# Attention in a two-layer backbone step: when the last tile of a half is awaited, and where the low weights are split

### What is the reference?

```python
q = (rms_norm(q_down, lw["g_q_norm"]) @ lw["w_q_up"]).reshape(b, l, MLA_HEADS, QK_NOPE + ROPE_DIM)
...
kv = jnp.einsum("bkr,rhd->bkhd", ckv, w_kv_up.reshape(KV_LORA, MLA_HEADS, QK_NOPE + V_DIM))
k_nope, v = kv[..., :QK_NOPE], kv[..., QK_NOPE:]
...
s = (jnp.einsum("bqhd,bkhd->bhqk", qn, k_nope)
     + jnp.einsum("bqhr,bkr->bhqk", qp, kpe))
pr = jax.nn.softmax(s.astype(jnp.float32) * ATTN_SCALE, axis=-1).astype(v.dtype)
return jnp.einsum("bhqk,bkhd->bqhd", pr, v)
```

### What does the change do?

VectorE subtracts the low weights of the tile two ahead before it awaits ScalarE's eviction and reports its own tile as taken, in every `take` but that of the rotary tiles, where only the output part comes between. TensorE awaits tile 6 alone before the first transposes (`turn(0)`), and tile 7 at head 2, ahead of the first output. VectorE takes tile 7 after head 1 is normalised and head 2's maxima are done. The high and low parts of half 0's last output move into the eviction of half 1's tile 1. The arithmetic is the same.

```diff
--- before.py
+++ after.py
@@ -681,6 +681,9 @@
                 if h + 2 < HALF:
                     scores(h + 2)
                 if h == 0:
+                    pe.wait_ge(taken.sem, taken.at(L, t0 + 7 + AHEAD))
+                    pe.wait_ge(v_ready.sem, v_ready.at(L, 2 * half + 1))
+                if h == 2:
                     pe.wait_ge(taken.sem, taken.at(L, t0 + 8 + AHEAD))
                     pe.wait_ge(v_ready.sem, v_ready.at(L, 2 * half + 2))
                 if h == HALF - 2:
@@ -948,6 +951,8 @@
                 t = STAGES[f"heads{half}"][0] + i
                 b = head_bank(half, t)
                 refill(L, t, t // RING, t % RING)
+                if half and i == 1:
+                    o_hi(L, HALF // 2 - 1)
                 if i in (0, 2):
                     act.activation(q_t[0:64, 2 * i:2 * i + 4:2, :], ps[0:64, b:b + 2, 0:T], ACT.Copy).then_inc(q_even.sem, 1)
                 elif i in (1, 3):
@@ -1001,7 +1006,8 @@
                     o_hi(L, base // 2 + h // 2 - 1)
             if half == 0:
                 evict(1, 1)
-            o_hi(L, base // 2 + HALF // 2 - 1)
+            else:
+                o_hi(L, base // 2 + HALF // 2 - 1)
 
         def o_hi(L, b):
 
@@ -1199,12 +1205,18 @@
 
         def attention_dve(L, dve, link, split, tick_taken, half):
             t0 = STAGES[f"heads{half}"][0]
+            def o_lo(b):
+                dve.wait_ge(y_hi_made.sem, y_hi_made.at(L, DB + b + 1))
+                dve.tensor_tensor(y_lo[:, b, :], ps[:, 6 + b % 2, 0:T], y_hi[:, b, :].bitcast(F32), ALU.subtract)\
+                   .then_inc(y_lo_made.sem, 1)
+
             def take(half, i):
                 t = STAGES[f"heads{half}"][0] + i
                 b = head_bank(half, t)
                 dve.wait_ge(used.sem, used.at(L, t + 1))
                 if i in (0, 2):
                     dve.tensor_copy(q_t[0:64, 2 * i + 1:2 * i + 4:2, :], ps[64:128, b:b + 2, 0:T]).then_inc(q_odd.sem, 1)
+                    split(L, t, t // RING, t % RING)
                     dve.wait_ge(q_even.sem, q_even.at(L, 2 * half + i // 2 + 1))
                     dve.wait_ge(q_odd.sem, q_odd.at(L, 2 * half + i // 2 + 1))
                     tick_taken()
@@ -1218,25 +1230,20 @@
                     dve.wait_ge(q_rot.sem, q_rot.at(L, 3 * g + 2))
                     tick_taken()
                     dve.tensor_tensor(rot[:, 0, :], rot[:, 0, :], rot[:, 1, :], ALU.add).then_inc(q_rot.sem, 1)
+                    if half and i == 1:
+                        o_lo(HALF // 2 - 1)
+                    split(L, t, t // RING, t % RING)
                 elif i < 6:
                     n = 4 * (i - 4)
                     dve.tensor_copy(k_t[0:64, n + 1:n + 4:2, :], ps[64:128, b:b + 2, :]).then_inc(k_odd.sem, 1)
+                    split(L, t, t // RING, t % RING)
                     dve.wait_ge(k_even.sem, k_even.at(L, 2 * half + i - 3))
                     dve.wait_ge(k_odd.sem, k_odd.at(L, 2 * half + i - 3))
                     tick_taken()
                 else:
+                    split(L, t, t // RING, t % RING)
                     dve.wait_ge(v_ready.sem, v_ready.at(L, 2 * half + i - 5))
                     tick_taken()
-                split(L, t, t // RING, t % RING)
-
-            for i in range(2 * half, 7):
-                take(half, i)
-            base = half * HALF
-
-            def o_lo(b):
-                dve.wait_ge(y_hi_made.sem, y_hi_made.at(L, DB + b + 1))
-                dve.tensor_tensor(y_lo[:, b, :], ps[:, 6 + b % 2, 0:T], y_hi[:, b, :].bitcast(F32), ALU.subtract)\
-                   .then_inc(y_lo_made.sem, 1)
 
             def maxima(h):
                 dve.wait_ge(scored.sem, scored.at(L, base + h + 1))
@@ -1256,15 +1263,19 @@
                 queries = p[:, CTX:PROB].rearrange("p (i n) -> p i n", i=2)
                 dve.tensor_tensor(queries, queries, spread(share[h % 2][:, 1:3], T), ALU.mult).then_inc(evened.sem, 1)
 
+            base = half * HALF
+            for i in range(2 * half, 7):
+                take(half, i)
             maxima(0)
             maxima(1)
             even(0)
-            take(half, 7)
             for h in range(HALF):
-                if h:
-                    even(h)
+                if h != 1:
+                    even(max(h, 1))
                 if h + 2 < HALF:
                     maxima(h + 2)
+                if h == 0:
+                    take(half, 7)
                 if h >= 4 and h % 2 == 0:
                     o_lo(base // 2 + h // 2 - 2)
             if half == 0:
@@ -1272,7 +1283,8 @@
             o_lo(base // 2 + HALF // 2 - 2)
             if half == 0:
                 take(1, 1)
-            o_lo(base // 2 + HALF // 2 - 1)
+            else:
+                o_lo(base // 2 + HALF // 2 - 1)
 
         block = ctx.enter_context(nc.Block())
```

### What does the profiler show before the change?

One profiled execution on the slowest core, in us unless ns is written; L12 is line 12 of the kernel. 1 busy time (PEld: TensorE's weight loads), 2 busy tenths in 40 slices (PEclk: granted clock), 3 DMA queues, 4 the chain that ended last, 5 costly groups with the idle time before them and its releaser, 6 DMA issues.

```text
span 1931.2 us, 29044 instructions
## 1 busy us (share of the span) xinstructions
PE 1802.9 (93%) x10840; PEld 1621.1 (84%) x10840; DVE 1058.0 (55%) x1691; ACT 877.9 (45%) x1533; POOL 38.0 (2%) x62
## 2 busy tenths in 40 slices
PE   3997999989999999999989889998999999999996
PEld 2985898769988889999979668977899997999995
DVE  1658655664333366564566577466542334656555
ACT  3544544663343363433365366266533335444343
POOL 1000000000000000000000000000000000000000
PEclk9999999999999999999999999999999999999998
DMA  7430334114346364333343212332232642333332
GB/s 315 143 110 12 115 117 136 56 61 138 121 159 256 110 239 142 125 124 110 120 150 110 87 58 99 131 109 77 75 130 88 261 186 77 121 124 126 127 124 87
DMA packets 56890, 244.10 MB, mean 126 GB/s; under 512 B 6432, under 2 KB 6512, under 8 KB 53072
## 3 DMA queue, kind: packets, MB, share of 16 engines
q1 hardware_dynamic: 49824, 181.43, 27.7%
q0 software_dynamic: 6960, 61.21, 8.1%
HBM read 238.64 MB, written 3.96 MB: 126 GB/s over the span
## 4 chain that ended last, share of the span: by engine, by line
PE 77%; DVE 12%; ACT 7%; issue 3%; DMA 1%; DVEq 0%; POOL 0%; SPq 0%; ACTq 0%; POOLq 0%
PE ps L1399 21%; PE ps L1400 21%; PE ps L1401 21%; DVE w_lo L2002 2%; PE ps L1477 2%; ACT w_hi L1710 2%; PE ps L643 1%; PE ps L672 1%; ACT region L940 1%; PE ps L706 1%; PE ps L658 1%; PE ps L580 1%; DVE region L1187 1%; PE ps L1525 1%; PE ps L715 1%
## 5 line engine op out<-in xcount | busy, mean ns | idle before, releaser
L1710 ACT ACTIVATE w_hi<-raw 128x1024 fp32r<-128x1024 f32 x344 | 363.6, 1057 | 654.2 <-PE ps L1401 653.4
L1399 PE MATMUL ps<-h_hi,w_hi 128*128 128x384 f32 x1632 | 560.1, 343 | 7.7 <-DVE h_lo L2006 4.8
L2002 DVE TENSOR_TENSOR w_lo<-raw,w_hi 128x1024 fp32r<-128x1024 f32 x280 | 348.7, 1246 | 396.8 <-ACT w_hi L1710 355.3
L1400 PE MATMUL ps<-h_lo,w_hi 128*128 128x384 f32 x1632 | 551.8, 338 | 0.0
L1401 PE MATMUL ps<-h_hi,w_lo 128*128 128x384 f32 x1632 | 551.7, 338 | 0.0
L1399 PEld LDWEIGHTS ps<-h_hi,w_hi 128*128 128x128 f32 x1632 | 307.8, 189 | 21.2 <-issue 11.6
L1400 PEld LDWEIGHTS ps<-h_lo,w_hi 128*128 128x128 f32 x1632 | 307.8, 189 | 2.4 <-issue 0.5
L1401 PEld LDWEIGHTS ps<-h_hi,w_lo 128*128 128x128 f32 x1632 | 307.5, 188 | 0.0
L1399 PE MATMUL ps<-in_hi,w_hi 128*128 128x384 f32 (+1 forms) x512 | 177.2, 346 | 7.4 <-DVE w_lo L2002 3.9
L1401 PE MATMUL ps<-in_hi,w_lo 128*128 128x384 f32 (+1 forms) x512 | 174.0, 340 | 0.0
L1400 PE MATMUL ps<-in_lo,w_hi 128*128 128x384 f32 (+1 forms) x512 | 174.0, 340 | 0.0
(11 more groups left out here) (267 smaller groups left out, 1924.3 us busy)
## 6 DMA issues: line engine op xcount, KB each, us to landing
raw<-in_weights SPq DMA_DIRECT2D x346, 512.0 KB, 3.5
region<-in_ada POOLq DMA_DIRECT2D x16, 2048.0 KB, 9.6
mix<-in_ada POOLq DMA_DIRECT2D x2, 1536.0 KB, 27.4
wide<-in_ada POOLq DMA_DIRECT2D x2, 1536.0 KB, 7.0
region<-in_ada POOLq DMA_DIRECT2D x2, 1536.0 KB, 7.3
region<-in_ada POOLq DMA_DIRECT2D x2, 1024.0 KB, 19.2
wide<-in_ada POOLq DMA_DIRECT2D x2, 1024.0 KB, 22.7
region<-in_state POOLq DMA_DIRECT2D x2, 1024.0 KB, 5.7
```

Of the source, the lines that this page charges most:

```text
L1399: pe.matmul(out, ah, bh, start=start, stop=False)
L1400: pe.matmul(out, ah, bl, start=False, stop=False)
L1710: act.activation(w_hi[:, j % AHEAD, :], raw[:, nxt, :], ACT.Copy).then_inc(hi_made.sem, 1)
L2002: dve.tensor_tensor(w_lo[:, j % AHEAD, :], raw[:, (j + AHEAD) % RING, :], w_hi[:, j % AHEAD, :].bitcast(F32), ALU.subtract).then_inc(lo_ma ...
```

### How fast was the old version?

| | before |
|---|---|
| time, median of 2 runs | 1926.51 us (1926.23 to 1926.79) |
| profiled execution: its time, its span | 1933.27 us, 1931.2 us |
| mean granted TensorE clock | 0.982 |
| TensorE matmul busy | 1802.9 us (93%) |
| VectorE busy | 1058.0 us (55%) |
| ScalarE busy | 877.9 us (45%) |
| instructions | 29044 |

### What did the forecast say?

TensorE, busy 93% of the span, was taken as the bound. Waits of 8.9 us a layer less 1.5 returning give 7.4 net, 14.8 in two layers; with 1.7 from the clock, 16.5 off 1926.5: 1910 us, range 1903 to 1919.

### Did it help?

Run time went down by 1.2%.

| | before | after |
|---|---|---|
| time, median of 2 runs | 1926.51 us (1926.23 to 1926.79) | 1903.85 us (1902.71 to 1904.98) |
| ratio, 95% interval | | 0.9877 (0.9849 to 0.9905) |
| profiled execution: its time, its span | 1933.27 us, 1931.2 us | 1902.71 us, 1900.9 us |
| mean granted clock | 0.982 | 0.989 |
| TensorE matmul busy | 1802.9 us | 1784.4 us |

The kernel is 22.7 us (1.2%) faster; 16.5 us had been forecast. The profiled execution of before was a long one, 6.8 us above the median of its timed runs, so the two spans differ by more (30.3 us) than the times do. Its mean clock, 0.982, is also near the lowest that this kernel showed (0.981 to 0.991 in 35 other executions), so it may hold more stretches of low clock than a usual one.

What follows compares the result with a forecast made beforehand.

Steps and rivals of the forecast that it cites:

- the low weights were late by order alone: First layer's attention: splitting before the awaited key eviction starts the split 1.1 us sooner; 2.8 of 3.5 us go.
- the wait of 1.5 us for the low part of half 0's output: Between the halves: the last output leaves the queue before the rotary copies, so 1.5 us go in a layer.
- the first heads of each half would give 7.9 us in all: First heads: waits of 3.4 and 1.2 us a layer go, about 1.5 us come back; 1.7 us from the clock.
- the wait for exponentials that should have gone: Before the third head's scores: swapping tile 6's order starts the first maxima about 1 us earlier, removing 1.2 us.
- 3.4 us a layer would go because the first transposes no longer await tile 7's eviction: Before each half's first transposes: without that await, and with tile 7's split behind the next head's maxima, 3.4 us go.
- TensorE's work per head (3.3 us) is longer than VectorE's (3.0 us): In attention's heads: the reason for holding it unlikely that VectorE becomes the limit; about 3.3 us against 3.0.
- a quarter of the clock's cost would be saved: Behind attention's idle time the clock falls four times; with the gap gone perhaps a quarter is saved, 1.7 us.
- four times 1.7 us: Cost of the clock's falls to 0.57 for 4 us behind idle time: some 1.7 us each, four times.
- VectorE might become the limit of the heads and give 1930 us: Rival in attention: tile 7's later split and extra maxima bring all waits back, longer clock falls; 1930 us, held unlikely.

### Why the direction was right and the gain too small

The forecast was 1910 us, a gain of 16.5 us, within a range of 1903 to 1919. The measured gain is 22.7 us (1903.85 us, ratio 0.9877, 0.9849 to 0.9905), which is the fast edge of that range: the ratio alone gives 1902.8 us of 1926.5. The main cause of the gain is the order of VectorE's queue in attention. Two moves in it carry nearly all: subtracting the low weights before ScalarE's eviction is awaited (alone 1914.1 us, 12.6 us less), and taking tile 7 only after head 1 is normalised and head 2's maxima are done, with TensorE awaiting it later (alone 1915.0 us, 11.7 us less). They overlap: at full clock a half's first heads, from the first scores to the first output, take 17.3 us in the old order, 15.6 with either move alone and 14.6 with both; with the second left out of the whole change the time was 1911.2 us. The third part, the last output of half 0 read earlier, took 1924.3 us alone (ratio 0.9983, 0.9961 to 1.0005), a gain that is not resolved.

**That the low weights were late by order alone: right.** In the trace of before they were split 1.1 us after the high ones were there. I forecast 2.8 of 3.5 us of waiting to go in each layer; 2.7 us went (0.8 is left). With the wait of 1.5 us for the low part of half 0's output, which went, these two terms were 4.3 us in a layer; the stretches that hold them, the tiles of half 0 and the end of half 0 with the tiles of half 1, became 9.4 us shorter in two layers against 8.6 forecast.

**That the first heads of each half would give 7.9 us in all (2.3 us of waits in each of four halves, 1.5 us a layer coming back, 1.7 us in all from the clock): this step failed.** They gave 13.6 us. The waits that came back were sized a little low, 0.57 and 0.49 us in each half against 0.75; the first of them is the wait for exponentials that should have gone and only moved, from head 2's scores to head 4's. What I left out is a wait that the trace of before doesn't show. In the old order VectorE stood still for 2.1 us until tile 7 was evicted, then made that tile's split, then took head 2's maxima, and only then normalised head 1, so the second transposes could not start sooner than that, whatever came first. At full clock the old order has 1.70 us of waiting before the first transposes and 1.27 us before the second, and the stretch takes 17.32 us; that was seen at a place where the clock happened not to fall. With three products that nobody reads added in the first gap the 1.27 us and the 17.32 us were the same. In the trace of before the clock was at half there, the same transposes and scores took 1.49 and 2.65 us instead of 0.82 and 1.68, and they filled the 1.27 us. The new order takes 14.6 us: 2.7 us less, four times, 10.9 us, where I had 6.2 us without the clock. Of these 4.7 us the unseen wait is 5.1 (1.27, four times), less 1.2 that came back beyond the forecast; 0.8 us are not accounted for. The clock gave another 2.7 us where I had 1.7.

**That 3.4 us a layer would go because the first transposes no longer await tile 7's eviction: wrong as a reason.** I named VectorE's later split beside it, but not that the gain hangs on it. With TensorE's wait alone moved and VectorE's order left, the kernel took 1932.8 us against 1927.9, ratio 1.0023 (0.9999 to 1.0046); the wait stood before the second transposes instead, 3.19 us long. With both sides moved the kernel took 1915.0 us; VectorE's side alone was not run. My argument that TensorE's work per head (3.3 us) is longer than VectorE's (3.0 us) holds once the heads follow one another evenly. In the first heads VectorE has tile 7's split of 1.23 us on top, and in the old order the 2.1 us of standing still ahead of it, and there its queue decides.

**That a quarter of the clock's cost would be saved: too little of the falls, and their price too high.** All four falls went. But with the three products added in the gap, which took the falls away and left head 1 as late, the time was 1926.2 us against 1926.7, ratio 0.999 (0.9969 to 1.0011), and the four stretches became 2.7 us shorter (0.4 to 1.2 us each), not the 6.8 us that my four times 1.7 us come to. The granted clock of attention before was 0.96 and 0.97 in the two layers, at half speed (1.2 GHz) for some 17 us of 240: 2 x (0.04 x 120.25 + 0.03 x 119.67). The Trainium skill, "TensorE: Matmul & The Clock Gate", section Terms, puts the penalty of throttled time at about that time times the share of the clock taken away. By that rule, as an estimate, half of 17 us, 8.5 us, would be lost. TensorE's busy time agrees, 8.2 us less after the change; the time of the stretches doesn't: 2.7 us. The slow instructions stood in part where TensorE would have waited for VectorE anyway. Where they did not, the price of 1.7 us was fair: with the low weights split early the first heads took 16.6 to 17.3 us where the clock fell and 15.6 where it did not.

**That VectorE might become the limit of the heads and give 1930 us:** it did not. From half 1's first output to its last low part nothing changed, 44.29 us in two layers before and after.

### What carries over to other kernels?

When an engine's wait is the target, follow the engine that it waits for through its own queue, to the next thing that is needed from it: a wait that is only taken off the one side comes up again behind it. A stretch at low clock in a trace can hide a second wait; read the same stretch where the clock did not fall, before sizing what a change will free. Work that another engine waits for belongs ahead of a wait that only reports something, as here the subtraction ahead of the wait for an eviction.

### What did the runs show that I had not expected?

The clock falls can be taken away by filling the gap: three products of 1.67 us in a wait of 1.7 us kept the granted clock at 1.00 in all four places of the profiled execution where it had been 0.82 to 0.90 over the stretch. It was worth little (2.7 us in the trace), because the falls sat largely on slack. And the falls do not come every time: with half 0's output moved alone the first heads of half 0 are in the old order, and they had a clock of 0.90 in the first layer and 1.00 in the second.

The kernel before took from 1918.98 to 1932.47 us in 22 runs, so 10 us between two single executions of it mean nothing. Time and mean granted clock go together in these 22 (correlation -0.78, some 1.35 us longer for each 0.001 less). That fits falls all over the kernel as a source of the spread, but does not show which is the cause; with those in attention filled the 10 runs still went from 1916.3 to 1928.1 us.
